# First modulation blocks issued at once, GpSimd's parameter loads held back, four norm transposes moved

## The edit

SyncE's two waits ahead of the first block are taken out, so it issues all eight blocks, and the projection's weights behind them, from the start. GpSimd waits for the parameter columns (`s_cols`) in place of the clearing of buffers (`s_memz`) before it issues its twelve parameter loads; its two constant loads stay where they were. `norm_T` can be given a range: in layer 0 the transposes for k = 0 to 3 run before the seventh modulation step, those for k = 4 to 7 where all eight were.

```diff
-            sp.wait_ge(s_cf, 16)
-            sp.wait_ge(s_rows, 16 * 9)
             def ada_rows(l, j, k):
                 return ada_w[l, k * P:(k + 1) * P, j * 2048:(j + 1) * 2048]
...
-            def norm_T(l):
+            def norm_T(l, ks=range(KT)):
 
                 pe.wait_ge(s_xn.h, s_xn.at(l, NT))
-                for k in range(KT):
+                for k in ks:
                     if k >= 4:
...
             for k in range(KT):
+                if k == KT - 2:
+                    norm_T(0, range(4))
                 pe.wait_ge(s_adaw[k], 16)
                 ada_step(0, k, adstage[k])
             ada_T(0)
 
             for l in range(DEPTH):
                 t0 = T0[l]
-                norm_T(l)
+                norm_T(l, range(4 if l == 0 else 0, KT))
...
                     g.dma_start(a_(EL + 640, LEVELS * P), const_mask).then_inc(s_cb, 16)
-                    g.wait_ge(s_memz, 1)
+                    g.wait_ge(s_cols, 1)
                     params()
```

## The computation

```python
s_lat = jax.nn.silu(c)
s_ctx = jax.nn.silu(c_ctx)
for l in range(DEPTH):
    mod = (s_lat @ ada_w[l] + ada_b[l])[:, None, :]      # ada_w[l]: 1024 x 6144
    modc = s_ctx @ ada_w[l] + ada_b[l]
    sh1, sc1, g1, sh2, sc2, g2 = jnp.split(mod, 6, axis=-1)
    h = modulate(x, norm1_g[l], sh1, sc1)                # rms_norm(x) * (1 + scale) + shift
    hc = modulate(ctx, norm1_g[l], csh1, csc1)
    mix, mixc = token_mixers(h @ w_in[l], hc @ w_in[l], ...)
    x = x + g1 * (mix @ w_out[l])
    # then hierarchical mixture of experts, 32 experts, top 2
```

## Where the time went without the edit

| | before |
|---|---|
| time, median of 3 runs | 1846.04 us |
| profiled execution, its own time / span | 1854.37 / 1852.5 us |
| PE busy | 1459.9 us (79%) |
| DVE, ACT, POOL busy | 405.4, 308.2, 349.7 us |
| mean granted TensorE clock | 0.879 of full |
| chain that ended last, by engine | PE 72%, DVE 13%, issue 5%, DMA 5%, ACT 4% |

### One profiled run, no edit

How to read it: one execution, slowest core, us unless ns; L and a number is a source line. 1 busy time by engine, 2 the same in 40 slices (tenths; PEclk the granted TensorE clock), 3 DMA queues, 4 the chain that set the end, 5 groups by cost and what they waited for, 6 DMA issues and landing times.

```text
span 1852.5 us, 17169 instructions
## 1 busy us (share of the span) xinstructions
PE 1459.9 (79%) x6124; PEld 620.3 (33%) x6124; DVE 405.4 (22%) x951; ACT 308.2 (17%) x561; POOL 349.7 (19%) x436
## 2 busy tenths in 40 slices
PE   4999867888488878888887299797588888888883
PEld 1433344545222222222222055554222222222221
DVE  1011377623300000000000312862300000000002
ACT  2002233411011010111110212431111111111111
POOL 2404144000011111111111234410011111111111
PEclk8999976989688898898887699799699899999987
DMA  9788600063399999999995610206399999999991
GB/s 330 256 311 321 250 1 1 2 238 120 118 383 412 416 409 406 407 419 420 417 416 225 240 61 1 91 24 249 159 389 413 408 402 417 415 394 417 418 401 72
DMA packets 96378, 521.06 MB, mean 281 GB/s; under 512 B 15372, under 2 KB 25864, under 8 KB 40272
## 3 DMA queue, kind: packets, MB, share of 16 engines
q1 hardware_dynamic: 80240, 500.19, 67.3%
q0 software_dynamic: 11904, 17.20, 2.7%
q10 hardware_dynamic: 4192, 3.11, 0.6%
HBM read 520.62 MB, written 21.30 MB: 293 GB/s over the span
## 4 chain that ended last, share of the span: by engine, by line
PE 72%; DVE 13%; issue 5%; DMA 5%; ACT 4%; POOL 1%; ACTq 0%; POOLq 0%; SPq 0%; DVEq 0%
PE ps L755 24%; PE ps L767 17%; PE ps L528 5%; PE ps L525 5%; PE ps L718 5%; DMA wt<-in_ada_w 3%; PE ps L748 3%; ACT ar L1027 2%; PE ps L761 2%; PE ps L479 2%; PE ps L582 2%; DVE ar L1507 2%; DVE ar L1504 2%; PE ps L567 1%; DVE wt L1290 1%
## 5 line engine op out<-in xcount | busy, mean ns | idle before, releaser
L755 PE MATMUL ps<-wt,ar 128*64 128x512 f32 x2080 | 464.4, 599 | 2.1 <-ACT ar L1021 2.1
L767 PE MATMUL ps<-wt,ar 128*64 128x512 f32 x1040 | 318.8, 770 | 36.9 <-DVE ar L1507 36.9
L755 PEld LDWEIGHTS ps<-wt,ar 128*64 128x64 f32 x2080 | 153.0, 139 | 302.2 <-issue 300.1
L1503 DVE TENSOR_TENSOR ar<-ar,ps 64x256 f32<-64x256 f32 x65 | 27.5, 423 | 913.7 <-ACT ar L1027 913.7
L767 PEld LDWEIGHTS ps<-wt,ar 128*64 128x64 f32 x1040 | 89.6, 172 | 222.7 <-issue 205.5
L1673 POOL COPY idsc<-ids 128x1 uint32 (+1 forms) x64 | 11.8, 184 | 758.9 <-ACT ar L1024 758.9
L761 PE MATMUL ps<-cf,ar 128*128 128x128 f32 x130 | 35.1, 356 | 145.9 <-DVE ar L1504 145.9
L528 PE MATMUL ps<-ar,wt 128*128 128x512 f32 (+1 forms) x320 | 119.5, 531 | 2.4 <-DVE ar L1128 2.4
L1021 ACT ACTIVATE ar<-ps 128x512 f32<-128x512 f32 x65 | 38.8, 597 | 478.8 <-PE ps L748 478.8
L1024 ACT ACTIVATE ar<-ps 128x512 f32<-128x512 f32 x65 | 38.8, 597 | 458.9 <-PE ps L767 458.9
L525 PE MATMUL ps<-wt,ar 128*128 128x512 f32 x224 | 97.8, 594 | 0.0
(11 more groups left out here) (271 smaller groups left out, 1232.4 us busy)
## 6 DMA issues: line engine op xcount, KB each, us to landing
wt<-in_expert_w_gate SPq DMA_DIRECT2D x65, 2048.0 KB, 9.8
wt<-in_expert_w_up SPq DMA_DIRECT2D x65, 2048.0 KB, 14.4
wt<-in_expert_w_down SPq DMA_DIRECT2D x65, 2048.0 KB, 12.1
wt<-in_ada_w SPq DMA_DIRECT2D x42, 1024.0 KB, 7.1
wt<-in_w_in SPq DMA_DIRECT2D x10, 1024.0 KB, 16.8
wt<-in_w_in SPq DMA_DIRECT2D x4, 2048.0 KB, 16.2
wt<-in_w_out SPq DMA_DIRECT2D x2, 4096.0 KB, 12.9
ar<-in_ada_w SPq DMA_DIRECT2D x6, 1024.0 KB, 16.6
```

The lines of the kernel that those rows point to most:

```text
L755: ins = mm(ps[64 * u:64 * u + 64, q, :], hs[:, q, k % 4, 64 * (k // 4):64 * (k // 4) + 64], wt[:, w0 + u * 4096 + k * 512:w0 + u * 4096 + ...
L767: ins = mm(ps[64 * u:64 * u + 64, 4 + q, :], hidT[:, 2 * (j % 2) + j // 2, :], wt[:, w0 + 8192 + j * D + u * 512:w0 + 8192 + j * D + (u + ...
```

## Timing with the edit

Run time stayed within half a per cent, up by 0.41%.

| | before | after |
|---|---|---|
| median | 1845.66 us (20 runs) | 1853.0 us (20 runs, 1843.11 to 1859.03) |
| ratio to before | | 1.0041 (95% interval 1.0026 to 1.0057) |
| profiled execution, own time / span | 1854.37 / 1852.5 us | 1852.8 / 1850.9 us |
| TensorE starts the first input projection at | 49.43 us | 54.80 us |

The kernel became 0.41% slower, some 7.6 us (0.0041 x 1845.66; the interval is 4.8 to 10.5 us). The two profiled executions hide it: the one of before happened to be 8.7 us above its kernel's median, the one of after lies at its median. So the spans can't be subtracted; the stage that was changed can.

The account below looks back on a forecast made before the run. Taken as bound by transfers until 49.4 us, then by the first norm; 1.7 us from the moved transposes plus 1.2 us from evacuations made about 3 us, forecast as 1842.8 us (3.2 us gained), range 1836.5 to 1848 us.

Parts of the forecast that it names:

- The blocks gain only what the DMA engines had free, 2.7 us: Modulation block loads: issued some 9.5 us sooner, they gain only the free DMA time, 2.7 us, perhaps 5 us.
- The norm's input lands at 24.2 us as before, or sooner: First norm: input lands at 24.2 us, normalised rows ready at 33.4 us; more gain if the input lands sooner.
- Half the transposes, then two steps, after the normalised rows: TensorE after 33.4 us: 16 transposes of about 0.16 us, two steps of 1.94 us, ending 39.9 not 41.6, gain 1.7 us.
- Four full banks save 1.2 us behind the steps: Evacuations into hT behind the steps: with four banks filled ahead, start 0.5 us sooner and lose a 0.6 us gap.
- The loads held back aren't saved: GpSimd's parameter loads: holding them back saves nothing, as they come later among the blocks; no size given.
- What is won at the start carries to the end: From the first input projection on, a dense TensorE run whose own progress releases later transfers: the gain should carry through.
- The way to slower: Input shares DMA engines with blocks, lands 5 us later; moved transposes hold last two blocks until 44.9 us: 2 us slower, 1848 us.
- the other case: First norm's input not delayed by the early blocks: steps end at 39.9 us, a total gain of 3 us, up to 6.

## Looking back

### Why the prediction was wrong

It forecast 1842.8 us, 0.17% faster, in a range of 1836.5 to 1848 us. Measured were 1853.0 us, 0.41% slower. The main cause: the eight early blocks share the 16 DMA engines with the 2 MB of tokens, which then land at 33.4 us instead of 24.2; half of the norm's transposes (16 of 32), put ahead of the last two modulation steps, make those steps wait for the tokens, so that they end at 48.7 us instead of 41.6 and the input projection starts 5.4 us later (54.8 us instead of 49.4). Taking either side away removes the loss: with all transposes behind the steps again the projection started at 49.9 us and the ratio to before was 1.0011; with the blocks waiting again it started at 48.1 us and the ratio was 1.0003; with the blocks early but the tokens issued ahead of them it started at 45.0 us and the ratio was 0.9983.

- *The blocks gain only what the DMA engines had free, 2.7 us.* Right. They were issued 9.6 us sooner (0.72 against 10.30), and the last landed at 36.9 us instead of 39.56.
- *The norm's input lands at 24.2 us as before, or sooner.* This is the step that failed. It took a landing time from the old trace, though the change put 8 MB onto the engines that carry it. In the first 15 us ScalarE's queue had moved 1.73 MB while the blocks' queue moved 0.21; afterwards they moved 0.81 and 3.57. The price was there to be read: in the kernel before, ScalarE's queue had moved 1.65 MB by 14 us, some 0.4 MB of them constants and rows, and the blocks' queue 0.05, so over half of the tokens had moved before the blocks took their share. The Trainium skill says, in "DMA: Bandwidth & Descriptors", section "Issuing engines are not separate DMA queues", that transfers of the scalar, sync and gpsimd engines run on the same 16 DMA engines and interleave; by that rule, the trace agrees (0.81 MB for 1.73). The Trainium skill says in the same page, section "Queues, rings and completion order", that each DMA engine takes the queues that it has work for in turn, packet by packet; the trace agrees too, with 306 and 299 packets of the two queues from 15 to 25 us.
- *Half the transposes, then two steps, after the normalised rows.* The structure was right and set the end: 42.7 + 3.7 + 2.4 = 48.8 us. The transposes were taken at 0.16 us each, the mean of 32 that ran at both levels of the clock, and took 0.23 (3.68 / 16): TensorE had been idle from 32.5 to 42.7 us, and its granted clock was 0.51 from 30 to 42 us, mostly the lower level of 1.2 GHz, and 0.50 while they ran. The other sixteen, at a granted 1.00, took 0.12 each (1.94 / 16). The two steps, together 2.36 us, were shorter than the 3.9 assumed, so the two errors nearly cancel.
- *Four full banks save 1.2 us behind the steps.* Open in size: from the end of the steps to the projection it took 7.8 us before (41.6 to 49.43) and 6.05 after (48.75 to 54.80), 1.8 us less, but the clock has a part in it. In the kernel before the granted clock was 0.50 until 46 us, in the kernel after 1.00 throughout this stretch; the transposes of the modulation's result alone took 0.66 us instead of 1.12. With the transposes moved and nothing else, this stretch took 7.2 us, and with the blocks waiting again 7.5 us; there the granted clock was 0.58 and 0.50 while the second half of the norm's transposes ran, and the stretch was only 0.3 to 0.7 us shorter than before. What the banks save by themselves is not shown.
- *The loads held back aren't saved.* Right. From 20 to 30 us the DMA engines were full and moved only 292 GB/s, where it had been 418. Held back, these loads still helped beside early blocks: without the hold the projection started at 57.1 us (the ratio, 1.0051, can't be told from 1.0041).
- *What is won at the start carries to the end.* Only in part. The lag of 5.4 us was 5.5 us at 300 us and 4.7 us at 870 us, and the intervals of all six ratios hold what the projection's start alone would give. But of the 2.1 us that the moved transposes alone won, 0.5 us was left at 60 us, since the granted clock was 0.50 as the projection began.
- *The way to slower.* It named the very mechanism, tokens later by 5 us and the last two blocks held, and put it at 1848 us, the upper end of the range. The delay was 9.2 us; with the 1.8 us gained behind it, 48.7 - 41.6 - 1.8 = 5.3 us. About half the delay was assumed, without a share of the DMA engines worked out, and the forecast went by the other case. The chance of 0.93 for within 0.5% covers the result, but that band reaches 9.2 us to either side of before, three times the gain that was forecast, so it says nothing for the mechanism.

The 5.4 us seen at the projection lies inside the measured 4.8 to 10.5 us. Where the 2 us between it and the midpoint, 7.6 us, come from stays open. The mean granted clock of the runs was lower after, 0.8824 (20 runs) against 0.8848 (47 runs of before), and among those runs of before 0.001 of clock goes with 1.1 us; by that fit, an estimate, 2.7 us go with the clock and 5.0 us with the rest. Whether the change lowered the clock is not shown.

### What to carry to other kernels

An early issue moves bytes ahead of other bytes: before issuing a bulk load sooner, list what else is in flight in that stretch, and work out anew when the small and the first-needed loads land. Work placed ahead of a step in an engine's order is a bet on its own input's arrival; move the load that feeds it first. Here the tokens ahead of the blocks turned a ratio of 1.0041 into 0.9983.

### What the runs showed of the hardware

- Full queues got equal numbers of packets, not equal bytes: 299 packets with 2.19 MB and 306 with 1.19 MB in the same 10 us. The queue with 4 KB rows fell behind the one with 8 KB rows. A third queue takes its turns too, however little it carries: from 24 to 27 us of the kernel after, SyncE's, ScalarE's and GpSimd's queues got 72, 73 and 71 packets, with 0.56, 0.30 and 0.02 MB, and 47.7%, 25.0% and 25.7% of the engines' time.
- Nine parameter rows of 0.5 to 48 KB, with 355 KB of constants ahead of them, landed at 7.4 us with neither blocks nor GpSimd's parameter loads beside them, at 10.2 us with the latter, at 15.1 us with the blocks, and at 20.5 us with both. With the tokens ahead of the blocks on SyncE's queue they landed at 12.0 us.
- A chain's share can fall without a gain. DMA's share of the chain went from 5% to 3% of the span; before, the chain went through three loads of modulation blocks of 9.2 to 9.4 us (at 86.8, 147 and 178 us), after through one of 10.6 us, and yet the lag in that stretch kept between 4.3 and 5.5 us. TensorE was busy for 8.8 to 8.9 us of each of the three before, so the loads landed just as it came free: at 95.99 us it had been idle 0.35 us. A length in the chain is not the engine's idle time.
